# A fifth group of block products in each layer's up projection, and two of them in a row

**Profile.** The page is one execution under the profiler, slowest core; times in us unless marked ns, Lnnn a source line. Parts: engine busy times, 40 slices in busy tenths (PEclk is TensorE's granted clock), DMA queues, the critical chain, the costliest instruction groups (busy, mean ns, idle before and its releaser), DMA issues.

```text
span 2965.4 us, 42626 instructions
## 1 busy us (share of the span) xinstructions
PE 2933.4 (99%) x16366; PEld 2453.3 (83%) x16366; DVE 1703.8 (57%) x2547; ACT 1394.1 (47%) x2318; POOL 1218.7 (41%) x862
## 2 busy tenths in 40 slices
PE   8999999999999999999999999999999999999998
PEld 7778888799988777788888888878787888889987
DVE  7974333497823878772116865168777520297732
ACT  6443344455533446664234545344566532355542
POOL 5335575410154543234455224554332354543243
PEclk9999999999999999999999999999999999999999
DMA  5234232233222523222333333244231233333322
GB/s 162 84 114 138 96 128 101 75 114 111 81 100 73 145 75 103 55 72 89 96 95 107 95 104 110 84 114 136 71 94 50 72 96 96 97 99 104 97 96 71
DMA packets 215047, 288.96 MB, mean 97 GB/s; under 512 B 42698, under 2 KB 122626, under 8 KB 213058
## 3 DMA queue, kind: packets, MB, share of 16 engines
q1 hardware_dynamic: 212354, 281.06, 31.3%
q0 software_dynamic: 880, 2.99, 0.3%
q10 hardware_dynamic: 1616, 2.23, 0.2%
HBM read 270.98 MB, written 4.72 MB: 93 GB/s over the span
## 4 chain that ended last, share of the span: by engine, by line
PE 91%; DVE 5%; ACT 2%; issue 1%; POOL 1%; SPq 0%; DMA 0%; ACTq 0%; DVEq 0%
PE half L917 70%; PE half L1246 4%; PE half L1249 4%; PE half L1248 4%; PE half L1405 2%; PE half L1419 2%; PE half L1383 1%; DVE arena L2549 1%; PE half L1388 1%; POOL wL L3661 1%; DVE nL L2556 0%; PE half L1481 0%; PE half L1172 0%; PE half L1189 0%; DVE rms L2540 0%
## 5 line engine op out<-in xcount | busy, mean ns | idle before, releaser
L3661 POOL TENSOR_TENSOR wL<-slot,wH 128x512 fp32r<-128x512 f32 (+1 forms) x840 | 1193.2, 1429 | 1717.3 <-ACT wH L1605 1716.0
L1605 ACT ACTIVATE wH<-slot 128x512 fp32r<-128x512 f32 (+1 forms) x840 | 515.9, 623 | 961.6 <-PE half L917 930.7
L917 PE MATMUL half<-arena_split,wH 128*128 128x512 f32 (+1 forms) x2432 | 735.9, 385 | 1.1 <-POOL wL L3661 0.6
L917 PE MATMUL half<-nH,wH 128*128 128x512 f32 x1792 | 709.6, 396 | 4.8 <-ACT arena L1618 2.3
L917 PE MATMUL half<-nH,wL 128*128 128x512 f32 x1792 | 698.5, 390 | 0.0
L917 PE MATMUL half<-nL,wH 128*128 128x512 f32 x1792 | 698.3, 390 | 0.0
L917 PEld LDWEIGHTS half<-arena_split,wH 128*128 128x128 f32 x2432 | 451.0, 188 | 94.0 <-POOL wL L3661 2.8
L917 PE MATMUL half<-arena_split,wL 128*128 128x512 f32 (+1 forms) x1216 | 466.4, 384 | 0.0
L917 PEld LDWEIGHTS half<-nH,wH 128*128 128x128 f32 x1792 | 336.4, 188 | 90.0 <-issue 18.5
L917 PEld LDWEIGHTS half<-nH,wL 128*128 128x128 f32 x1792 | 336.3, 188 | 71.8
L917 PEld LDWEIGHTS half<-nL,wH 128*128 128x128 f32 x1792 | 336.6, 188 | 67.8 <-issue 1.4
(11 more groups left out here) (423 smaller groups left out, 4495.7 us busy)
## 6 DMA issues: line engine op xcount, KB each, us to landing
slot<-in_w_in SPq DMA_DIRECT2D x344, 256.0 KB, 2.7
slot<-in_w_up SPq DMA_DIRECT2D x272, 128.0 KB, 2.1
slot<-in_w_down SPq DMA_DIRECT2D x132, 256.0 KB, 2.7
arena<-in_w_up SPq DMA_DIRECT2D x168, 128.0 KB, 2.4
slot<-in_w_branch SPq DMA_DIRECT2D x64, 256.0 KB, 2.7
slot<-in_w_out SPq DMA_DIRECT2D x48, 256.0 KB, 2.7
arena<-arena SPq DMA_DIRECT2D x40, 256.0 KB, 4.3
slot<-in_w_gate SPq DMA_DIRECT2D x48, 128.0 KB, 2.2
```

The costliest lines, as they stand in the source:

```text
L917: mm = pe.matmul(dst, lhsT, rhs, start=(k == 0 and m == 0), stop=(k == last and m == 2))
L1605: act.activation(wH[:, p, 0:cols], slot[:, s, 0:cols], ACT.Copy).then_inc(weights_high, 1)
L3661: pool.tensor_tensor(wL[:, p, 0:cols], slot[:, s, 0:cols], plainly(wH[:, p, 0:cols]), ALU.subtract)\
```

**Timings so far.**

| | before |
|---|---|
| time, median of 3 runs | 2966.03 us (2965.78 to 2966.09) |
| the profiled execution, its span | 2967.32 us, 2965.4 us |
| TensorE busy | 2933.4 us, 99% of the span |
| VectorE, ScalarE, GpSimd busy | 57%, 47%, 41% |
| granted TensorE clock, mean | 0.999 |
| chain that ended last, TensorE's share | 91% |
| TensorE's waits between 2640 and 2835 us | none |
| loads of the blocks (arena from w_up) | 168 of 128 KB, median 2.4 us to landing |

**Task.**

```python
h = rmsnorm(x, ffn_norm[l])
u = causal_dwconv(h @ w_up[l], conv_w[l], conv_b[l])     # 1024 -> 2 * 2816, then three taps along the tokens
a, b = jnp.split(u, 2, axis=-1)
x = x + (jax.nn.silu(a) * b) @ w_down[l]
```

**Modification.** Groups 3, 5, 6, 8 and 9 of each layer become block products, where 3, 5, 7 and 9 were before. Groups 6 and 9 (LAYER_SECOND) come right behind another product group; they have an order of VectorE's work of their own (second_group), and buffers of the weight parts that go on in turn (LAYER_BUFFERS). The four blocks of all groups stay in the same places. ScalarE's work on the following group is skipped or moved where that group is a product group too. In the first part of a layer, all eight loads of the second mixing linear are issued ahead of the partner copies, where four were issued behind them.

```diff
@@ -58,7 +58,10 @@
 SPLITS = 4
 
 
-LAYER_PRODUCTS = (3, 5, 7, 9)
+LAYER_PRODUCTS = (3, 5, 6, 8, 9)
+LAYER_SECOND = (6, 9)
+LAYER_BUFFERS = {3: (2, 0, 1, 2, 0, 1, 2), 5: (2, 0, 1, 2, 0, 1, 2), 6: (0, 1, 2, 0, 1, 2, 0),
+                 8: (2, 1, 0, 2, 1, 0, 2), 9: (1, 0, 2, 1, 0, 2, 1)}
 FIRST = [[("xa", 8, 1)], [("zv0", 8, 1), ("zv1", 8, 1), ("zu0", 8, 1), ("zu1", 8, 1), ("ga0", 8, 1), ("gb0", 8, 1)],
          [("glu", 4, 1), ("ga1", 8, 1), ("pa0", 4, 1), ("pa1", 4, 1), ("pb0", 8, 1), ("gb1", 8, 1), ("pb1", 8, 1)],
          [("wo0", 8, 1), ("wo1", 8, 1), ("wk0", 8, 1), ("wk1", 8, 1), ("wv0", 8, 1), ("wv1", 8, 1),
@@ -70,7 +73,9 @@
           ("gt3a", 8, 1), ("br3a", 4, 1)],
          [(f"{s}{n}b", u, 1) for n in range(4) for s, u in (("gt", 8), ("br", 4))],
          [("wo0", 8, 1), ("wo1", 8, 1)],
-         [(f"up{g}", 7, 0) if g in LAYER_PRODUCTS else (f"up{g}", 8, 2) for g in range(NG)] + [("dn0", 22, 1), ("dn1", 22, 1)]]
+         [part for g in range(NG) for part in
+          ([(None, 2, 0)] if g - 1 in LAYER_SECOND else []) + [(f"up{g}", 7, 0) if g in LAYER_PRODUCTS else (f"up{g}", 8, 2)]] +
+         [("dn0", 22, 1), ("dn1", 22, 1)]]
 
 
 def units_of(units):
@@ -78,7 +83,7 @@
 
 
 def pad_units(parts):
-    n = sum((p[1] if p[0] == "loop" else 1) * sum(len(units_of(u)) for _, u, dmas in (p[2] if p[0] == "loop" else p) if dmas)
+    n = sum((p[1] if p[0] == "loop" else 1) * sum(len(units_of(u)) for name, u, dmas in (p[2] if p[0] == "loop" else p) if dmas or name is None)
             for p in parts)
     return parts + [[(None, -n % SLOTS, 0)]]
 
@@ -103,7 +108,7 @@
 
 def product_buffer(stage, g, nth):
 
-    return ((len(PRODUCTS) * (g - 2) if stage == "a" else 0) + nth + 2) % 3
+    return (len(PRODUCTS) * (g - 2) + nth + 2) % 3 if stage == "a" else LAYER_BUFFERS[g][nth]
 
 
 class Ring:
@@ -127,20 +132,21 @@
                         if name and not dmas:
                             key, g = (stage + name, l), int(name[2:])
                             self.units[stage + name] = units
-                            layer_quads += stage == "b"
+                            layer_quads += stage == "b" and g not in LAYER_SECOND
                             for c, quad in enumerate(QUADS):
-                                if stage == "b":
+                                if stage == "b" and g not in LAYER_SECOND:
                                     self.quad_landed[key + (quad,)] = S5_LANDED + 4 * 64 * layer_quads
                                     self.quad_room[key + (quad,)] = quad_owner[c]
                                     quad_owner[c] = before + QUAD_READ[quad]
                                     continue
-                                s = c + 4 * (g % 2)
+                                in_slots = quads_in_slots(stage, g)
+                                s = c + 4 * in_slots
                                 pieces[s] += 64
                                 self.quad_landed[key + (quad,)] = pieces[s]
-                                space = max(owner[2 * c], owner[2 * c + 1]) if g % 2 else quad_owner[c]
+                                space = max(owner[2 * c], owner[2 * c + 1]) if in_slots else quad_owner[c]
                                 self.quad_room[key + (quad,)] = max(space, seen[s])
                                 seen[s] = before + QUAD_SEEN[quad]
-                                if g % 2:
+                                if in_slots:
                                     owner[2 * c] = owner[2 * c + 1] = before + QUAD_READ[quad]
                                 else:
                                     quad_owner[c] = before + QUAD_READ[quad]
@@ -538,7 +544,9 @@
 
         def quad_landed(name, quad, l=0):
 
-            sem = landed[QUADS.index(quad) + 4 * (int(name[3:]) % 2)] if name[0] == "a" else S["blocks_landed"]
+            g = int(name[3:])
+            own = name[0] == "a" or g in LAYER_SECOND
+            sem = landed[QUADS.index(quad) + 4 * quads_in_slots(name[0], g)] if own else S["blocks_landed"]
             return sem, ring.quad_landed[(name, l, quad)]
 
         def product_whole(name, what):
@@ -823,13 +831,10 @@
                         load("bqC", lin(w, r, c0), l, units=range(1 + PAIRS, KD))
                         continue
                     load("b" + name, lin(w, r, c0), l, units=range(4))
-                    mix2 = cols((FOX_F, 8), (IDX_W, 4), (DSA_V, 64), (SWA_V, 128))
                     if name == "qB":
-                        load("bmix2", mix2, l, units=range(4))
+                        load("bmix2", cols((FOX_F, 8), (IDX_W, 4), (DSA_V, 64), (SWA_V, 128)), l)
                     if name in roped:
                         partners(*roped[name])
-                    if name == "qB":
-                        load("bmix2", mix2, l, units=range(4, KD))
                     load("b" + name, lin(w, r, c0), l, units=range(4, KD))
 
                 def gate(n, c, units=None):
@@ -2464,8 +2469,10 @@
                     product_high(name, "P4", l)
                     act.wait_ge(S["fifth_added"], 2 * i + 1)
                     copy_bank(name, "U3", "P7", 3)
-                    ahead(f"bup{g + 1}", l)
-                    conv_first(g)
+                    if g + 1 not in LAYER_PRODUCTS:
+                        round_units(f"bup{g + 1}", l, 0, [0, 1], 512)
+                        conv_first(g)
+                        round_units(f"bup{g + 1}", l, 0, [2, 3], 512)
 
                 conv_first(0)
                 conv_second(0)
@@ -2482,9 +2489,10 @@
                     if g == LAYER_PRODUCTS[0]:
                         conv_silu(1)
                     other_products(g)
-                    conv_second(g)
-                    others(f"bup{g + 1}", l)
-                    conv_silu(g)
+                    if g + 1 not in LAYER_PRODUCTS:
+                        conv_second(g)
+                        others(f"bup{g + 1}", l)
+                        conv_silu(g)
                 for g in range(4):
                     whole_high(g, before)
                 ahead("bdn0", l)
@@ -3055,9 +3063,9 @@
 
             def product_before(name):
 
-                if name in (f"aup{FIRST_PRODUCTS}", f"bup{LAYER_PRODUCTS[0]}"):
-                    return None
-                return name[:3] + str(int(name[3:]) - (1 if name[0] == "a" else 2))
+                groups = range(FIRST_PRODUCTS, NG) if name[0] == "a" else LAYER_PRODUCTS
+                nth = groups.index(int(name[3:]))
+                return name[:3] + str(groups[nth - 1]) if nth else None
 
             def sum_s1(name, l=0):
 
@@ -3608,9 +3616,32 @@
                     product_rest(name, "P4", l)
                     add_fifth(name, "U3", 3)
 
+                def second_group(g):
+
+                    name = f"bup{g}"
+                    product_rest(name, "P1", l)
+                    sum_s1(name, l)
+                    sum_s2(name, l)
+                    product_rest(name, "P5", l)
+                    sum_s3(name, l)
+                    product_rest(name, "P6", l)
+                    taps(g - 1, 0)
+                    product_rest(name, "P2", l)
+                    product_rest(name, "P7", l)
+                    sum_s4(name, l)
+                    add_fifth(name, "U2", 1)
+                    product_rest(name, "P3", l)
+                    taps(g - 1, 1)
+                    product_rest(name, "P4", l)
+                    multiply(g - 1)
+                    add_fifth(name, "U3", 3)
+
                 first_group(LAYER_PRODUCTS[0])
                 for g in LAYER_PRODUCTS[1:]:
-                    later_group(g)
+                    if g in LAYER_SECOND:
+                        second_group(g)
+                    else:
+                        later_group(g)
                 taps(NG - 2, 0)
                 taps(NG - 2, 1)
                 multiply(NG - 2)
```

**After the run.** New time over old: 1.0015, so close to no change.

The changed kernel takes 2970.7 us (median of 20 runs, 2969.55 to 2972.13); the kernel before, run beside it, takes 2966.2 us. The ratio is 1.0015 (95% interval 1.0009 to 1.0021): 4.5 us slower, within 0.2%. The profiled execution spans 2969.1 us, against 2965.4 before, at the same granted clock of 0.999.

The account below looks back on a forecast made before the run. TensorE was taken to set the time where the change acts. From 2966 us, 3.3 us saved by product groups and 6.8 us of stalls added gave 2969.5 us, range 2962.3 to 2975.5.

Parts of the forecast that it names:

- The saving of a product group: Up groups: a product group takes 20.15 us against 21.79 plain, saving 1.64; one more per layer, 3.3 us in all.
- the second group of a pair waits: Groups 6 and 9, right behind a product group: blocks land late, VectorE works without pause; 1.7 us stalls each, 6.8 in all.
- moving the second mixing linear's loads is worth nothing: Second mixing linear, first part of each layer: matmuls near it hardly wait, so moving its loads saves nothing.

**Why the prediction was right, and where two of its steps were not.**

The forecast was 2969.5 us, within 0.2% of the kernel before, and 2970.7 us was measured. The direction and the mechanism of the loss were right. That the sum came so near was luck: the loss was 6.0 us too small, a saving of 4.7 to 4.8 us was put at nothing, and the two nearly offset each other.

**The saving of a product group, 1.64 us, held.** It came from 21.79 us for a plain group and 20.15 for seven block products. With VectorE's order in the second groups changed, two product groups in a row took 40.32 us, that is twice 20.16.

**That the second group of a pair waits held; the size was too small.** The step said: the blocks land one microsecond ahead of the group; VectorE's work on the convolution of the group before (the taps) makes the low part of the fourth product's weights (P2's rest) late; the sum S4 comes so late that ScalarE's copy, for which the fifth product P7 waits, is late too; 1.7 us a group. Its own times give only 1.4 us, the 0.4 of P2 included; how they became 1.7 isn't said. In group 6 the trace shows each: S1 can start 1.14 us ahead of the group, P2 waits 0.45 us, and P7 0.76 us for the copy behind S4. These two waits cost 1.7 to 1.9 us in each of the four groups, 7.35 us in all against the 6.8 of the forecast. What the sum left out are two other waits. The rest of the seventh product, P4, stands behind the second taps and is late in every group; that cost 0.8 us in each, 3.13 in all. And in group 9 the blocks land 1.2 us later in the same order of work, so that the second product, P5, waits as well: 1.0 us in each layer, and 0.4 in group 6 of the second layer, 2.36 in all. The four groups lost 2.48, 3.65, 3.06 and 3.65 us, 12.8 us instead of 6.8.

**That moving the second mixing linear's loads is worth nothing was wrong.** Its reason was that the matmuls there hardly wait. They did: in the first layer TensorE waited 1.10 us in that linear and 0.42 us at the next unit, for GpSimd, which followed ScalarE, which waited up to 2.72 us for each of the last four units' transfers. These were issued behind the partner copies, for which SyncE stood 14.2 us. The linear took 13.21 and 12.91 us in the two layers before, and 10.70 in both with the loads moved. The list of waits before had 4.1 us of waits for GpSimd over the whole run, 3.1 of them in these two places; the step did not follow them there. With this move alone the kernel took 2962.23 us against 2966.22, and with the groups alone, the loads left as before, 2976.37 us.

**The main cause of the measured outcome** is therefore: groups 6 and 9 lose 12.8 us because VectorE has the first taps ahead of P2's rest, S4 behind P7's rest (and ScalarE's copy for P7 behind S4) and the second taps ahead of P4's rest, and starts on the group only when its blocks have landed in their one place. The two product groups more save 3.3 us and the earlier loads some 4.8 us, so by these numbers 4.7 us remain lost, and 4.5 were measured. That the order is a cause is shown: with the rests and S4 put ahead of the taps, the same work took 2960.18 us, 10.5 us less. That the late landing is one too is shown as well: with places of their own for the blocks and the order as it was, the time was 2964.37 us, 6.3 us less: groups 6 and 9 then lost 3.4 us in all, and group 10 waited 1.5 us in each layer for its own loads. The two parts cannot be added: most of the waits need both.

VectorE does its work in the order given: P2's high part, which its rest needs, was ready at 1715.93, and the rest started at 1719.14, when the taps were done. The Trainium skill, "Perfetto Trace Analysis", section "Tensor Engine Instruction (MATMUL, LD_WEIGHTS)", says that ScalarE, VectorE and GpSimd take their instructions strictly in order; the trace agrees, by these 3.2 us.

SyncE's wait of 14.2 us before the partner copies held up the loads behind them: these were issued from 960.84 us on, and with the loads moved from 945.79. The Trainium skill, "DMA: Bandwidth & Descriptors", section "Anatomy of one DMA — SWDGE (gpsimd) path", says of transfers issued from GpSimd that a semaphore is waited for on the issuing sequencer, ahead of dispatch, and not in the DMA engines. Here SyncE issues, and its timeline agrees.

What stays open: why the blocks land later in group 9. The last of the four transfers of the block that S1 waits for (A22) was issued 3.46 us ahead of the group's due start in group 6 and in group 9 alike; it took 3.4 us to land in group 9 of both layers, and 2.2 and 2.8 us in group 6. A transfer of instructions (16 KB in one packet) ran at the same time in group 9, and none of that size in group 6. The same held in two more kernels, that with the loads left as before and that with the changed order: 3.2 to 3.8 us with such a transfer, 2.3 to 2.7 without. That it is the cause was not tried. Nor was another order on ScalarE alone: it stood idle for 3.44 us until S4 was there, and its copy for P7 was behind that wait.

**What to carry to other kernels.**

Where a step that saves matmuls puts two demanding stages in a row, lay out the order of the helping engines by the moment at which TensorE wants each piece: work with a late deadline (here the taps of the group before) goes behind work with an early one, with no work saved, and here that was worth 10.5 us. Then compare with the kernel that had no such step: here the up groups ended only 0.5 us shorter than before, as the wait for the late blocks remained. Before saying that a part of a kernel has no wait, find the place of each wait in the whole list of waits; 1.5 us of waits for GpSimd were here the end of a chain that began with the order of issues on SyncE, and ending it made that place 2.5 us shorter. A place that is written again as soon as it is read makes a stage's start depend on the end of the one before; count the issue time of the loads too.

**What the runs showed of the hardware.**

The issue of one block's four transfers (128 KB each) took SyncE about 1.8 us (starts 0.37 to 0.48 us apart and 0.43 us each, in the trace after), not much less than the 2.5 us (median of 200) that one took to land. A TensorE wait that the profile calls "issue" was a wait for a ScalarE copy that ended 0.1 us before: where a row names no releaser, the other engines' rows at that moment can show it. A restart of TensorE after a wait cost about 0.24 us beyond the wait shown: group 6 lost 2.48 us with three waits of 1.77 us in all, group 9 lost 3.65 with four of 2.73.
